# A three-layer network in one program: one block instead of six, a final norm by products of ones, and a compression stacked on 128 rows

## What was changed

All stages become classes that are run in one block, in the old order; where a barrier stood, the first users of each PSUM bank and tile wait on semaphores. At four seams work is moved: the first three output products run in the last steps of the first attention, eight matmuls each; the compression's last products run behind the first piece of the next stage; the first halves of the next projections and the first decay gate run between the last band units; one branch product runs ahead of the last head sum. The retention's product of ones moves one step later, behind a first quarter of a product. The compression puts even shifts on rows 0 to 63 and odd shifts on rows 64 to 127, with both head groups side by side in the columns: 16 matmuls of 128 rows and 68 columns for keys and values together, two behind each matmul of the third query product. At the end, a product with a matrix of ones gives the sum on all partitions, ScalarE takes the root from PSUM and VectorE the reciprocal of a 128-row tile.

```diff
@@ opening
-                src = proj[:, (NKC, NVC)[i], :].rearrange("p (n r) -> p r n", r=16)
-                act.activation(xs[:, i, :, 0:32], src, ACT.Copy).then_inc(cmp_x, 1)
-                act.activation(xs[:, i, :, 32:34], par("pe_k" if i == 0 else "pe_v").rearrange("p (h r) -> p r h", h=2),
-                               ACT.Copy).then_inc(cmp_x, 1)
+                for odd in range(2):
+                    to_ = slice(odd * 64, (odd + 1) * 64)
+                    for g in range(2):
+                        src = proj[g * 64:(g + 1) * 64, (NKC, NVC)[i], :].rearrange("p (n r) -> p r n", r=16)
+                        act.activation(xs[to_, i, :, g, 0:32], src[:, odd:16:2, :], ACT.Copy).then_inc(cmp_x, 1)
+                        pe_ = par("pe_k" if i == 0 else "pe_v")[to_].rearrange("p (h r) -> p r h", h=2)
+                        act.activation(xs[to_, i, :, g, 32:34], pe_[:, odd:16:2, :], ACT.Copy).then_inc(cmp_x, 1)
...
-                for r in range(16):
-                    for g in range(2):
-                        rows = slice(g * 64, (g + 1) * 64)
-                        mm = pe.matmul(bank[6 + g][:, 34 * i:34 * i + 34], w1[rows, i, r, :, :].rearrange("p h e -> p (h e)"),
-                                       xs[rows, i, r, :], start=r == 0, stop=r == 15)
+            i = step // 4
+            for r in range(step % 4 * 2, step % 4 * 2 + 2):
+                mm = pe.matmul(bank[6][:, 68 * i:68 * i + 68], w1[:, i, r, :, :].rearrange("p h e -> p (h e)"),
+                               xs[:, i, r, :, :].rearrange("p g n -> p (g n)"), start=r == 0, stop=r == 7)
...
-        query(1, pe_then=windows(0), act_then=swap_then(4), dve_then=together_then(3))
-        query(2, pe_then=windows(1), act_then=all_of(halves, swap_then(5)), dve_then=together_then(4))
+        query(1, act_then=swap_then(4), dve_then=together_then(3))
+        query(2, between=windows, act_then=all_of(halves, swap_then(5)), dve_then=together_then(4))
@@ seams
+                    if s >= NU0:
+                        out0.dense.product(pe, s - NU0, 0, KD)
...
+                        if s == 0:
+                            keys_values_cmp(pe)
...
+                        else:
+                            pe.wait_ge(rotated, 6)
+                            pe.wait_ge(*opening.taken(2))
+                            pe.wait_ge(*opening.taken(3))
...
+                    summed_now = [h for h, k in stages.get(s - 1, ()) if k == 5]
+                    if summed_now:
+                        dense.product(pe, s // 2, s % 2 * 4, s % 2 * 4 + 1)
+                    for h in summed_now:
+                        pe.wait_ge(r_cut, 4 * h + 2)
+                        pe.wait_ge(r_added, 3 * h + 3)
+                        pe.matmul(bank[3][:, :], ones, rsum, start=True, stop=True).then_inc(r_sum, 1)
+                    dense.product(pe, s // 2, s % 2 * 4 + (1 if summed_now else 0), s % 2 * 4 + 4)
...
+                    if s == NU:
+                        Linear.half(pe, 0)
+                        values(NU - 2)
+                        pe.wait_ge(b_exp, NU)
+                        Linear.gate(pe, 0)
+                        Linear.half(pe, 1)
+                    if s == NU + 1:
+                        Linear.half(pe, 2)
...
+                branches.dense.product(pe, 0)
                 head_sums(3)
@@ end
+                if i == 15:
+                    act.activation(warm[:, 0:4], warm[:, 0:4], ACT.Sqrt)
+                finish(act, i)
...
+        def root_row(row):
+            return lambda act, ps, own: act.activation(row, ps, ACT.Sqrt, bias=con("eps"), scale=1.0 / D)
+
+        def invert(row, *more):
+            def hook(dve, done):
+                dve.wait_ge(*done)
+                dveq(dve.reciprocal(row, row))
...
-                pcols = len(jobs)
-                jobs.append(pfac.columns_job(pdiag, [raw["summed"]]))
-            if i == 3:
+            if i == 2:
                 for n in at_gate:
                     jobs[n]["late"] = len(jobs)
-                jobs.append(pfac.row_job(pdiag, 0, pcols))
...
+                jobs.append(dict(mats=[(ones, ple_acc)], out=whole, eng="act", evac=root_row(ple_row),
+                                 needs=[raw["summed"]], dve_then=invert(ple_row)))
...
-        run_stages(Linear, branches, Experts, tail, Store)
+        run_stages(opening, Weave, out0, Second, lead2, Band, Linear, branches, Experts, tail, Store)
```

More of the change, by code:

```diff
@@ L8 @@
 from contextlib import ExitStack
+from functools import partial
 import numpy as np
@@ L459, in build, with __init__, taken @@
         class Products:
-            def __init__(self, jobs, upto=None, abreast=()):
+            def __init__(self, jobs, upto=None, abreast=(), begun=0, made=0, begin=None):
                 self.dense, self.upto, self.abreast = Jobs(jobs, range(6)), upto, abreast
+                self.begun, self.made, self.begin = begun, made, begin or {}
+            def taken(self, b):
+                nb = len(self.dense.banks)
+                n = len(self.dense.jobs)
+                return self.dense.done_at[max(x for x in range(n) if x % nb == b)]
             def sync(self, sp):
+                if "sync" in self.begin:
+                    self.begin["sync"](sp)
                 self.dense.issue(sp, self.upto)
             def tensor(self, pe):
-                for n in range(len(self.dense.jobs)):
+                for n in range(self.begun):
+                    self.dense.product(pe, n, KD)
+                for n in range(max(self.begun, self.made), len(self.dense.jobs)):
                     if n not in self.abreast:
@@ L756, in begin_dve @@
             for m in range(1, KD):
-                raw["add"](dve, m)
+                raw0["add"](dve, m)
             dve.wait_ge(cst_loaded, 16)
@@ L880, in hook @@
                 mm.then_inc(cmp_mm, 1)
-            return hook
         def halves(act, done):
             act.wait_ge(cmp_mm, 2)
-            for g in range(2):
-                act.activation(ab[:, g, :, :].rearrange("p i n -> p (i n)"), bank[6 + g][:, 0:68], ACT.Copy)\
-                   .then_inc(cmp_ab, 1)
+            act.activation(ab[:, :, :, :].rearrange("p i g n -> p (i g n)"), bank[6][:, 0:136], ACT.Copy).then_inc(cmp_ab, 1)
         def halves_sum(pe):
-            pe.wait_ge(cmp_ab, 2)
+            pe.wait_ge(cmp_ab, 1)
@@ L993, in build @@
         for t in range(TT):
[L994 removed]
+            groups.append(dict(first=len(units0), y=proj[:, MZ:MZ + 4, t * P:(t + 1) * P]))
             for some in several(t):
@@ L1053, in build @@
         memory_products(1, MK1)
-        plan = [[x for q in quarters[len(quarters) * s // NU:len(quarters) * (s + 1) // NU] for x in q] for s in range(NU)]
+        plan0 = [[x for q in quarters0[len(quarters0) * s // NU:len(quarters0) * (s + 1) // NU] for x in q] for s in range(NU)]
+        for n in range(2):
+            jobs[n]["needs"] = [opening.taken(n)]
         dense = Jobs(jobs, (0, 1))
+        dense0 = dense
         assert len(turning) == 8
-        ends = {n: s for s in range(NU) for n, lo, hi in plan[s] if hi == 8}
+        ends = {n: s for s in range(NU) for n, lo, hi in plan0[s] if hi == 8}
         turn_at = {}
@@ L1080, in build, with sync, tensor @@
             sem("c_score"), sem("c_copied"), sem("c_shifted"), sem("c_exp"), sem("c_scaled"), sem("c_turn"), sem("c_turned"))
[L1082 to L1093, removed]
+        class Weave:
+            @staticmethod
+            def sync(sp):
+                dense0.issue(sp)
+            @staticmethod
+            def tensor(pe):
+                for s in range(NU0 + 3):
+                    if s >= NU0:
+                        out0.dense.product(pe, s - NU0, 0, KD)
+                    if s < NU0:
+                        for n, lo, hi in plan0[s]:
+                            dense0.product(pe, n, lo, hi)
+                        if s == 0:
+                            keys_values_cmp(pe)
+                        u = units0[s]
                         if s > 0:
                             pe.wait_ge(a_exp, s)
+                        else:
+                            pe.wait_ge(rotated, 6)
+                            pe.wait_ge(*opening.taken(2))
+                            pe.wait_ge(*opening.taken(3))
                         w = u["w"]
@@ L1195, in _ @@
                 dve.wait_ge(gated, 1)
-                for s in range(NU + 5):
-                    if s < NU:
-                        for n, lo, hi in plan[s]:
+                for s in range(NU0 + 5):
+                    if s < NU0:
+                        for n, lo, hi in plan0[s]:
                             if hi == 8:
-                                dense.take(dve, "dve", n)
-                        u = units[s]
+                                dense0.take(dve, "dve", n)
+                        u = units0[s]
                         nj, w = u["n"], u["w"]
@@ L1233, in _, with scalar @@
                         put_together(dve, r)
```

(159 more changed lines are left out.)

284 lines of the change are left out of this document (126 added, 158 removed).

## The computation

```python
def nsa_compress(a, pe, w1, w2):          # 31 windows of 32 tokens, stride 16; once for keys, once for values
    idx = np.arange(n_cmp)[:, None] * 16 + np.arange(32)[None, :]
    blocks = a[:, idx] + pe[None, None, :, None, :]
    hid = jax.nn.silu(jnp.einsum('bnlgd,lde->bnge', blocks, w1))
    return jnp.einsum('bnge,ef->bngf', hid, w2)
...
    x = even_layer(x, mem_n, ...); x = odd_layer(x, mem_n, ...); h = rms_norm(x, final_norm_g)
    ...                                    # third layer
    h = h + merged @ w_out
    h = h + expert_choice_ffn(rmsnorm(h, norm_ffn), w_router, w_gate, w_up, w_down)
    ple_gate = jax.nn.sigmoid(rmsnorm(h, norm_ple) @ w_ple_gate)
    h = h + ple_gate * (p @ w_ple)
    return rmsnorm(h, norm_final)
```

## Where the time went without the edit

| what | value |
| --- | --- |
| profiled execution, its span | 2241.75 us, 2240.0 us |
| PE busy | 2179.0 us (97%) |
| DVE, ACT busy | 655.6 us (29%), 538.3 us (24%) |
| mean granted TensorE clock | 0.99 |
| all waits of PE for PEq L488 (block barrier) | 5.8 us in 3, longest 3.8 us |
| waits of PE for PEq L1082 and L1763 (block barriers) | 1.1 us, 1.0 us |
| wait of PE for att_p L1231 (last attention unit) | 2.5 us |
| waits of PE for ret_sum L1547 | 3.3 us in 4 |
| wait of PE for gk L2058 (last head sum) | 2.2 us |
| wait of PE for cmp_hidv L903 | 1.6 us |
| wait of PE for ple_gate L536 | 1.4 us |
| ACT copy cmp_x<-proj 128x512 (L866), two of them | 1.05 us each |
| product of 12 instructions with 512 columns, steady | 5.42 us |
| product of 16 instructions with 512 columns, steady | 7.11 us |

### Its profile

How to read it: one execution, slowest core, us unless ns; L and a number is a source line. 1 busy time by engine, 2 the same in 40 slices (tenths; PEclk the granted TensorE clock), 3 DMA queues, 4 the chain that set the end, 5 groups by cost and what they waited for, 6 DMA issues and landing times. The chain is left out here.

```text
span 2240.0 us, 20063 instructions
## 1 busy us (share of the span) xinstructions
PE 2179.0 (97%) x8164; PEld 1069.5 (48%) x8164; DVE 655.6 (29%) x1123; ACT 538.3 (24%) x1057; POOL 0.2 (0%) x4
## 2 busy tenths in 40 slices
PE   9999999999999999999999899999999999999897
PEld 5455565544444545444444455554444434333346
DVE  3355544313211322312342434332140010100035
ACT  3635442310010231311123333321031000000023
POOL 0000000000000000000000000000000000000000
PEclk9899999999999999999999999999999999999999
DMA  8211111222222111133221121121438999999961
GB/s 223 69 38 38 48 66 49 60 99 75 75 75 76 47 47 59 43 85 82 81 76 38 38 76 38 38 77 59 190 136 349 409 409 393 409 409 409 409 236 38
DMA packets 166075, 317.62 MB, mean 142 GB/s; under 512 B 45088, under 2 KB 76960, under 8 KB 165984
## 3 DMA queue, kind: packets, MB, share of 16 engines
q1 hardware_dynamic: 163632, 314.28, 38.7%
q10 hardware_dynamic: 2352, 2.06, 0.3%
HBM read 313.88 MB, written 2.10 MB: 141 GB/s over the span
## 5 line engine op out<-in xcount | busy, mean ns | idle before, releaser
L415 PE MATMUL bank<-hT,ring 128*128 128x512 f32 (+1 forms) x1632 | 735.1, 602 | 11.0 <-PEq L488 5.8
L415 PEld LDWEIGHTS bank<-hT,ring 128*128 128x128 f32 (+1 forms) x1632 | 304.7, 191 | 371.9 <-issue 362.9
L415 PE MATMUL bank<-ring,hT 128*128 128x512 f32 (+2 forms) x576 | 218.4, 538 | 0.0
L415 PEld LDWEIGHTS bank<-ring,hT 128*128 128x128 f32 x576 | 103.5, 190 | 107.8 <-issue 105.1
L2400 PE MATMUL bank<-wide,xg 128*64 128x512 f32 x608 | 146.0, 595 | 3.2 <-DMA wide<-in_w_exp_gate 2.9
L415 PE MATMUL bank<-rz,ring 128*128 128x512 f32 x256 | 111.3, 592 | 0.0
L2400 PEld LDWEIGHTS bank<-wide,xg 128*64 128x64 f32 x608 | 45.9, 137 | 88.1 <-issue 88.0
L2400 PE MATMUL bank<-ring,xg 128*64 128x512 f32 x360 | 85.7, 595 | 1.1 <-DMA ring<-in_w_exp_gate 1.1
L415 PEld LDWEIGHTS bank<-rz,ring 128*128 128x128 f32 x256 | 48.6, 190 | 61.2 <-issue 61.0
L2561 DVE TENSOR_TENSOR xT<-bank,xT 128x512 f32<-128x512 f32 x32 | 22.1, 692 | 165.5 <-PE bank L2314 165.4
L1249 ACT ACTIVATE att_pt<-bank 128x1024 f32<-128x1024 f32 (+1 forms) x37 | 35.3, 955 | 144.8 <-PE bank L1116 144.8
(11 more groups left out here) (440 smaller groups left out, 2263.3 us busy)
## 6 DMA issues: line engine op xcount, KB each, us to landing
wide<-in_w_exp_gate SPq DMA_DIRECT2D x76, 512.0 KB, 11.9
wide<-in_w_exp_up SPq DMA_DIRECT2D x76, 512.0 KB, 11.4
ring<-in_l_w_in SPq DMA_DIRECT2D x18, 2048.0 KB, 7.8
wide<-in_w_exp_down SPq DMA_DIRECT2D x66, 512.0 KB, 13.9
ring<-in_w_exp_down SPq DMA_DIRECT2D x54, 512.0 KB, 14.3
ring<-in_w_exp_gate SPq DMA_DIRECT2D x50, 512.0 KB, 9.8
ring<-in_w_in SPq DMA_DIRECT2D x10, 2048.0 KB, 7.8
ring<-in_w_exp_up SPq DMA_DIRECT2D x40, 512.0 KB, 11.7
```

What stands on the lines that cost most here:

```text
L415: mm = pe.matmul(self.out(n), *mats[i], start=i == 0, stop=i == len(mats) - 1)
```

## Measured

The kernel now needs 1.5% less time.

The changed kernel takes 2205.53 us (median of four runs, 2204.18 to 2207.25), the kernel before 2239.72 us; the ratio is 0.985, 95% interval 0.9833 to 0.9867. That is 34.2 us by the medians. The forecast was 2201 us, 2191 to 2216.

What follows compares the result with a forecast made beforehand. TensorE, busy 97% of the span, was taken as the bound. Opening 13, band 8, retention 3, first attention's end 5, two barriers 2, head sum 3 and end 5 sum to 39 us: 2201 us, range 2191 to 2216.

Steps and rivals of the forecast that it cites:

- That the gain would be the waits of TensorE: Whole kernel: every TensorE wait removed shortens the time, if no other engine is late instead; some 61 us were idle.
- The forecast of 8: End of the band stage: fillers return 8 us from waits of 4.79 and 0.95 us and about 4 us slow instructions.
- The last head sum: Wait at the last head sum: moved work was to return 2 to 3 us.
- That the compression would return 6 us in instructions and 2.7 us of slow clock, less 3 us on ScalarE: Opening: windows of 8.2 us shrink to about 2, slow clock of 2.7 leaves, ScalarE's copies hold TensorE about 3.
- The slow product behind the first window: Opening: 16 instructions take 9.76 us where neighbours take 7.1; this 2.7 us of slow clock was to leave.
- That the end would return 5 us: Kernel's end: shorter norm chain saves some 3 us; first gate factor's 1.4 us wait and two small products add 2.
- Retention, block ends, end of the first attention: Retention sums return 3 us, the remaining two barriers 2, the end of the first attention 5.
- the opening's 4 us too many: Opening: 16 us leave, including barrier, slow product and hidden-layer wait; ScalarE's delay takes about 3; net 13 us.
- The strongest way to the other side: Waits return as semaphore waits at old barriers, sixteen narrow copies precede the memory norm: about 2245 us; slower 0.03.

## Afterwards

### Why the prediction was right, and where a term was off

**The main cause.** TensorE bounds this kernel, and the change fills its waits at the seams between stages with work moved from the neighbouring stage. With one block kept and only that work put back in its old order, the kernel took 2225.24 us, 21 us more than the changed kernel (by the ratios to the kernel before, 0.9943 against 0.985), and five waits of before came back to the tenth: 4.8 us for the last band unit, 3.3 for the retention sums, 2.5 for the last attention unit, 2.2 for the last head sum, 1.6 for the compression's hidden layer. With the moves kept and four of the five block ends put back, it took 2214.98 us, 11 us more. The end of before, put back alone, cost 4 us (4.6 in the traces), and the compression of before, put back alone, nothing (ratio 0.9845). So some two thirds of the gain is the moved work and a third the four block ends. The four differences, 21 + 11 + 4 - 1, make 35 us of some 34, so they seem to share little, though each is known only to some 4 us either way. The moves were put back together and not one by one; how the gain divides among the seams is read from the traces. The fifth block end, between band and linear attention, wasn't tried by itself, since ScalarE's first decays now run ahead of it and need VectorE's part from behind it.

**That the gain would be the waits of TensorE: right.** Its idle time fell from 61.0 to 39.5 us. A wait often costs more than its length, because the instructions behind it run at the lower clock. The second of these two stretches of the kernel before shows it, behind the wait for the last band unit; the first, in the opening, shows the lower clock with TensorE busy throughout and no wait ahead (busy time by stretch: stretch, us, busy us of PE, PEld, DVE, ACT and POOL, granted clock, DMA share, GB/s):

```profile
70.00:74.00 4.00, 4.00 (x14) 2.28 (x13) 1.28 (x3) 3.98 (x12) 0.00 (x0) 0.50 0.00 0
...
1246.00:1250.00 4.00, 3.86 (x26) 3.54 (x28) 0.08 (x1) 1.02 (x1) 0.00 (x0) 0.50 0.02 4
```

The same view of the changed kernel, at the same seam of the band:

```profile
1225.00:1231.00 6.00, 6.00 (x28) 2.75 (x27) 2.31 (x4) 3.75 (x8) 0.00 (x0) 1.00 0.27 99
```

And of the changed kernel with the old compression, in the opening:

```profile
70.00:74.00 4.00, 4.00 (x11) 1.77 (x10) 2.04 (x5) 4.00 (x13) 0.00 (x0) 1.00 0.01 2
```

A granted clock of 0.50 is 1.2 GHz, 1.00 is 2.4 GHz. Behind the 4.79 us wait eight turns (transposing matmuls) took 1.97 us at the lower level, and 1.04 us in the changed kernel, where no wait stands ahead of them; in one block with the moved work back in its old order the wait was 4.79 us again and the turns took 1.96 us. That is why the end of the band stage returned 9.4 us for waits of 4.8 and 0.95 us. The forecast of 8 had counted 4 us of slow instructions and expected some of them to stay; nearly all of it came. The last head sum returned 4.1 us instead of 2 to 3 for the same reason: its product took 3.42 us behind the wait and takes 1.88 us now.

**That the compression would return 6 us in instructions and 2.7 us of slow clock, less 3 us on ScalarE: wrong, it returns nothing that can be measured.** Three figures of this term were off; two of them are sizes, one is a misreading.
- The instructions. A quarter of them was expected at the old rate, 2 us in all. Two matmuls behind each query matmul take 0.44 us (a step of 1.31 us less 0.87 for the two query instructions), 3.5 us for eight steps: each instruction now streams 68 columns instead of 34, and takes 0.11 us instead of 0.06. The windows of before take 7.4 us at full clock. The saving is 3.9 us, not 6.2.
- The wait. ScalarE's sixteen narrow copies take 6.4 us (58.85 to 65.26) where two wide and two small ones took 2.3, and they stand ahead of the memory squares, so that TensorE waited 3.87 us for the memory's sums: all of the saving. The prediction had 4 us more on ScalarE and 3 us of wait, and did not count the 1.7 us of slow product behind the wait. What slows that product stays open: with the windows of before it follows without a wait and takes 8.81 us as well, at a granted clock of 0.79 from 80 to 88 us in both kernels. With the copies on VectorE, which was idle for 9.73 us there, the kernel took 2200.18 us, wait and slow product were gone, and the next stage started 5.3 us sooner.
- The slow product behind the first window (9.76 us for 16 instructions) was counted as the compression's doing. With the old windows in the changed kernel the same product takes 7.13 us and the granted clock stays at 1.00, although the instructions ahead are the same. So the narrow windows alone do not bring the loss on; what does stays open. In the changed kernel another product, at 107.00 us, shows such a loss (7.11 us for 12 instructions instead of 5.42), and with the old compression it takes 5.42. The Trainium skill, page "TensorE: Matmul & The Clock Gate", section "What's actually happening", says of the matmuls that run at the lower clock when a kernel starts that their number varies from run to run. The traces show something like it in the middle of a kernel: the changed kernel and the one with only its end put back have the same opening, and the memory's column sums and the product behind them took 0.58 and 8.81 us in the one, 0.98 and 9.20 us in the other.

**That the end would return 5 us: nearly right, 4.6, with its parts shifted.** The chain behind the last gate product was expected to shrink by 3 us and shrank by 1.7: the reciprocal of a 128x256 tile takes 1.75 us, which the sum did not price by itself, against 0.17 us for the small one of before, and the root's table load of 1.28 us stands between the last sigmoid and the last square. Among the gate products 2.9 us came back instead of 2.

**Retention, block ends, end of the first attention: as forecast.** 3.4 us against 3; 1.1 us against 1 for the block end ahead of the band; 5.3 us for the end of the first attention with the block end behind the next stage, against 6.

**The sum** was 39 us, and the profiles give 37.0: the opening's 4 us too many (of its 9.2, moreover, 1.3 us are there before the first changed instruction, with the first column sums at 34.45 us instead of 35.78; the five other traces have them from 34.35 to 35.21) stand against some 2 to 3 us too few at band and head sum. That these errors offset each other is luck; with band and head sum as forecast, the time would still have been inside the range of 2191 to 2216. By the medians the gain is 34.2 us, 5 us less than forecast.

**The strongest way to the other side** was that the waits come back as semaphore waits where the barriers stood, and that ScalarE's narrow copies hold up the memory norm, for 2245 us in all. The first happens when the moved work is taken away, and costs 21 us; with the moved work there the waits stay away. The second did happen, with the 3.87 us wait, and cost as much as the stacking saved.

### What to carry to other kernels

Where one engine is busy 97% of the span, list its waits, add the slow instructions behind each, and move independent work of a neighbouring stage into them. Moving the work did not, for the most part, need the single block: four of the five block ends could be put back with all moved work kept, and cost 11 us of their own; only where band and linear attention meet does the moved work, as it is written here, cross into the next block on ScalarE too. Merging the blocks without moving work returned 12 of 34 us here, the 4 us of the new end among them. Before a rearrangement saves instructions on the bounding engine, count what it adds on the engine that prepares its operands, and whether something on the critical path is queued behind that: here 4.1 us more on ScalarE ate 3.9 us on TensorE, and an idle engine beside it could do the same copies in 0.37 instead of 0.63 us.

### What the runs showed of the hardware

- A copy of 64 rows by 256 elements with this strided source took 0.63 us on ScalarE and 0.37 us on VectorE. The wide one of 128 by 512 took 1.05 us on ScalarE: half the rows and half the columns cost more than half the time.
- A reciprocal of 128x256 took 1.75 us, a product of two tiles of that size 0.42 us. The Trainium skill, page "Vector Engine (DVE) Microarchitecture Reference", section "Anatomy of a single slice", says that reciprocal takes an iterated division which uses the whole pipeline. The trace shows no such chain, but a time 4.2 times that of the product.
- A block end held TensorE for 0.84 to 1.27 us in seven cases (four in the kernel before, three with four ends put back). Behind the opening it was 3.81 us before, and 4.64 us with the end put back, where ScalarE's swaps ran until 94.05 us and TensorE had been done at 89.86.
